# Gate slabs by seven half-block products, and the opening in channel halves

**Profiler page.** The page is one execution under the profiler, slowest core; times in us unless marked ns, Lnnn a source line. Parts: engine busy times, 40 slices in busy tenths (PEclk is TensorE's granted clock), DMA queues, the critical chain, the costliest instruction groups (busy, mean ns, idle before and its releaser), DMA issues.

```text
span 3006.9 us, 49161 instructions
## 1 busy us (share of the span) xinstructions
PE 2977.1 (99%) x17179; PEld 2584.9 (86%) x17179; DVE 1657.6 (55%) x2214; ACT 1048.0 (35%) x1846; POOL 2075.4 (69%) x1583
## 2 busy tenths in 40 slices
PE   7999999999999999999999999999999999999999
PEld 5878978888889988887889998899888878899987
DVE  5753365889178742364347662577523652477631
ACT  4362153121146620232017650366301320166600
POOL 3614575888778887654777887788876546778874
PEclk9999999999999999999999999999999999999999
DMA  5202262322333333331223333333334313333332
GB/s 222 88 29 63 73 236 71 99 98 80 96 99 103 112 89 107 116 106 64 90 98 99 104 97 96 100 107 102 95 96 136 99 56 98 98 99 98 107 90 83
DMA packets 323100, 300.60 MB, mean 100 GB/s; under 512 B 6652, under 2 KB 316924, under 8 KB 319264
## 3 DMA queue, kind: packets, MB, share of 16 engines
q1 hardware_dynamic: 319056, 290.55, 30.5%
q10 hardware_dynamic: 3920, 8.36, 1.0%
HBM read 292.60 MB, written 2.10 MB: 98 GB/s over the span
## 4 chain that ended last, share of the span: by engine, by line
PE 96%; DVE 1%; DMA 1%; ACT 1%; issue 1%; SPq 0%; DVEq 0%; ACTq 0%
PE pm L2641 16%; PE pm L2643 16%; PE pm L2642 16%; PE pm L2770 8%; PE pm L2771 8%; PE pm L2772 8%; PE pa L2641 2%; PE pa L2643 2%; PE pa L2642 2%; PE pm L2720 1%; PE pm L2721 1%; PE pm L2722 1%; PE pm L3041 1%; DMA modraw<-in_w_mod 1%; PE pm L2671 1%; PE pa L3084 1%
## 5 line engine op out<-in xcount | busy, mean ns | idle before, releaser
L776 POOL TENSOR_TENSOR wlo<-raw,whi 128x512 fp32r<-128x512 f32 (+1 forms) x784 | 977.2, 1278 | 16.4
L772 POOL TENSOR_SCALAR whi<-raw 128x2048 fp32r<-128x2048 f32 (+1 forms) x196 | 336.5, 1717 | 699.8 <-PE pm L2643 326.5
L2641 PE MATMUL pm<-hh,whi 128*128 128x512 f32 x1064 | 421.2, 396 | 2.2 <-DVE sil L2408 2.2
L2643 PE MATMUL pm<-hh,wlo 128*128 128x512 f32 x1064 | 414.3, 389 | 0.0
L2642 PE MATMUL pm<-hl,whi 128*128 128x512 f32 x1064 | 414.3, 389 | 0.0
L794 POOL TENSOR_TENSOR wlo<-raw,whi 128x512 fp32r<-128x512 f32 x216 | 288.2, 1335 | 58.6 <-ACT whi L1445 41.1
L2770 PE MATMUL pm<-tsets,whi 128*128 128x256 f32 x1152 | 326.0, 283 | 0.0
L2771 PE MATMUL pm<-tsets,whi 128*128 128x256 f32 x1152 | 326.0, 283 | 0.0
L2772 PE MATMUL pm<-tsets,wlo 128*128 128x256 f32 x1152 | 326.0, 283 | 0.0
L2641 PE MATMUL pm<-uh,whi 128*128 128x512 f32 x836 | 325.4, 389 | 0.0
L2642 PE MATMUL pm<-ul,whi 128*128 128x512 f32 x836 | 325.2, 389 | 0.0
(11 more groups left out here) (549 smaller groups left out, 6755.0 us busy)
## 6 DMA issues: line engine op xcount, KB each, us to landing
raw<-in_w_ffn SPq DMA_DIRECT2D x88, 1024.0 KB, 5.3
raw<-in_w_in SPq DMA_DIRECT2D x61, 1024.0 KB, 5.1
raw<-in_w_ffn SPq DMA_DIRECT2D x64, 704.0 KB, 4.6
raw<-in_w_up SPq DMA_DIRECT2D x22, 1024.0 KB, 5.1
raw<-in_w_out SPq DMA_DIRECT2D x12, 1024.0 KB, 5.1
raw<-in_w_down SPq DMA_DIRECT2D x16, 704.0 KB, 4.6
modbuf<-in_w_mod SPq DMA_DIRECT2D x10, 1024.0 KB, 5.6
modraw<-in_w_mod SPq DMA_DIRECT2D x8, 1024.0 KB, 19.7
```

The lines of the kernel that those rows point to most:

```text
L772: nc.gpsimd.tensor_scalar(h, r, 1.0, 1.0, ALU.mult, ALU.mult).then_inc(hi_done, 1)
L776: last = nc.gpsimd.tensor_tensor(o[:, c], r[:, c], h[:, c].bitcast(F32), ALU.subtract)
L2641: nc.tensor.matmul(out, wh, ah, start=start, stop=False)
L2643: return nc.tensor.matmul(out, wl, ah, start=False, stop=stop)
```

**Starting point.**

| | before |
|---|---|
| time, median of 3 runs (range) | 3009.11 us (3007.6 to 3009.39) |
| the profiled execution's own time | 3008.7 us |
| its span | 3006.9 us, 49161 instructions |
| TensorE (PE) busy | 2977.1 us, 99% |
| weight load (PEld) busy | 2584.9 us, 86% |
| GpSimd (POOL) busy | 2075.4 us, 69% |
| VectorE (DVE) busy | 1657.6 us, 55% |
| ScalarE (ACT) busy | 1048.0 us, 35% |
| granted TensorE clock | 0.999 of full speed |
| chain that ended last | PE 96%; DVE 1%; DMA 1%; ACT 1%; issue 1% |

**Task.**

```python
# first block, start
mod_l = (jax.nn.silu(c) @ w_mod[l] + b_mod[l])[:, None, :]
mod_c = (jax.nn.silu(c_ctx) @ w_mod[l] + b_mod[l])[None, None, :]
sh1, sc1, g1, sh2, sc2, g2 = jnp.split(mod_l, N_MOD, axis=-1)
...
pl = _modulate(_rmsnorm(xl, norm1_w[l]), sh1, sc1) @ w_in[l]
...
# second block, mixing layer l (of 2)
h = rmsnorm(x, g_mix[l])
proj = h @ w_in[l]
q_sb, k_sb, v_sb, q_r, k_r, v_r, g_r, u_p, gate = jnp.split(proj, split_points, axis=-1)
...   # y_sb: stick-breaking attention, y_ret: retention, y_pool: pooling
gates = jax.nn.sigmoid(gate.astype(jnp.float32)).reshape(B, S, N_BRANCHES, D)
merged = (gates[:, :, 0] * (y_sb @ w_branch_sb[l]) + gates[:, :, 1] * (y_ret @ w_branch_ret[l])
          + gates[:, :, 2] * (y_pool @ w_branch_pool[l]))
x = x + merged.astype(x.dtype) @ w_out[l]
```

**Modification.** Three things are done. In the mixing layers, the nine gate slabs of rounds two to four are computed by seven half-block products of 84 matmuls on 256 tokens, with the same helpers as the feed-forward layers; their weight sums are made in the rounds. The sums of the activations (`set_sums`, `set_round`, `set_rest`) are made during the retention stage, in place in `x` after it was scaled by the norm's gain; `x` itself is copied to DRAM before and read back before the output projection adds to it. The merge on VectorE is interleaved with the low parts of the next slab's operands, the branch weights are split in four pieces, and the first round's pool branch goes to `pm` instead of `pa`. In the opening, the modulation weights are loaded, multiplied and turned in two halves of the channels, and the first slab's products over channel blocks 0 to 3 stand ahead of the second half.

```diff
             for dst, name in ((col, "cols"), (ident, "c_ident")):
                 sp.dma_start(dst[:], io[name]).then_inc(const_loaded, 16)
             sp.dma_start(x[:].rearrange("p k t -> p (k t)"), io["xT"]).then_inc(x_loaded, 16)
+
+            wm = io["w_mod"][0].rearrange("(k p) n -> k p n", p=P)
+
+            def mod_columns_of(half, k):
+
+                for_half = [a.rearrange("p (e h c) -> p h e c", e=2, h=2)[:, half] for a in (modraw[k][:], wm[k][:, 0:MOD_W])]
+                sp.dma_start(*for_half).then_inc(mod_loaded[MOD_GROUP[KD * half + k]], 16)
+
+            first_w = raw[0][:].rearrange("p k n -> p (k n)")
+            for k in range(KD):
+                if k == KD - 2:
+                    sp.dma_start(first_w[:, 0:FIRST_K * SLAB], io["w_first"][:, 0:FIRST_K * SLAB]).then_inc(mod_loaded[FIRST_GROUP], 16)
+                mod_columns_of(0, k)
             sp.dma_start(cx[:].rearrange("p k t -> p (k t)"), io["ctxT"]).then_inc(ctx_loaded, 16)
-
-            wm = io["w_mod"][0].rearrange("(k p) n -> k p n", p=P)
             for k in range(KD):
-                sp.dma_start(modraw[k][:], wm[k][:, 0:MOD_W]).then_inc(mod_loaded[MOD_GROUP[k]], 16)
-            sp.dma_start(raw[0][:].rearrange("p k n -> p (k n)"), io["w_first"]).then_inc(raw_loaded[0], 16)
+                mod_columns_of(1, k)
+            sp.dma_start(first_w[:, FIRST_K * SLAB:], io["w_first"][:, FIRST_K * SLAB:]).then_inc(raw_loaded[0], 16)
...
+                    if i == 2:
+                        sp.wait_ge(sq_done, 8 * (NORMS1 + 3 * l + 1) + KD)
+                        sp.dma_start(io["x_kept"], x[:].rearrange("p k t -> p (k t)")).then_inc(x_moved, 16)
...
+                        sp.wait_ge(slab_used, s0 + 25)
+                        for k in range(0, KD, KD // 2):
+                            sp.dma_start(x[:, k:k + KD // 2, :].rearrange("p k t -> p (k t)"), io["x_kept"][:, T * k:T * (k + KD // 2)]).then_inc(x_moved, 16)
...
+            def split_branches(loaded, g, l, j):
+
+                pool.wait_ge(raw_loaded[1], 16 * loaded)
+                r, h, o = (a[1][:].rearrange("p k n -> p (k n)") for a in (raw, whi, wlo))
+                n0 = pieces_before(2 * l) + 4 + 8 * (j - 1)
+                for n, c in enumerate((3, 0, 1, 2)):
+                    c = slice(2 * SLAB * c, 2 * SLAB * c + 2 * SLAB)
+                    if n in (1, 2):
+                        pool.wait_ge(op_used, product_used(2 * l, g, 4 + n))
+                    if n == 3:
+                        pool.wait_ge(slab_used, mix_slab(l) + 13 + 4 * j)
+                    pool.sem_inc(tick, 1)
+                    nc.gpsimd.tensor_scalar(h[:, c], r[:, c], 1.0, 1.0, ALU.mult, ALU.mult).then_inc(first_split, 1)
+                    pool.wait_ge(first_split, n0 + 2 * n + 1)
+                    pool.sem_inc(tick, 1)
+                    nc.gpsimd.tensor_tensor(o[:, c], r[:, c], h[:, c].bitcast(F32), ALU.subtract).then_inc(first_split, 1)
+                pool.wait_ge(first_split, n0 + 8)
+                pool.sem_inc(hi_done, 1)
+                pool.sem_inc(split_done, 1)
+
...
                 s0 = mix_slab(l)
                 for i in range(10):
                     split(s0 + i, i % 2, loads_before(l, 1, i % 2) + i // 2 + 1)
                 n0, n1 = (loads_before(l, 1, b) + 5 for b in range(2))
-                with pool.Fori(0, 4) as j:
-                    split(s0 + 10 + 4 * j, 0, n0 + 1 + 2 * j)
-                    split(s0 + 11 + 4 * j, 1, n1 + 1 + 4 * j)
-                    split(s0 + 12 + 4 * j, 0, n0 + 2 + 2 * j)
-                    split(s0 + 13 + 4 * j, 1, n1 + 4 + 4 * j)
+                split(s0 + 10, 0, n0 + 1)
+                split(s0 + 11, 1, n1 + 1)
+                split(s0 + 12, 0, n0 + 2)
+                split(s0 + 13, 1, n1 + 4)
+                pool.wait_ge(gr_step, 3 * (2 * l) + 1)
+                with pool.Fori(1, 4) as j:
+                    seven_split(0, n0 + 1 + 2 * j, mix_seventh(l, 3 * j - 3), mix_work)
+                    seven_split(1, n1 + 1 + 4 * j, mix_seventh(l, 3 * j - 2), mix_work)
+                    seven_split(0, n0 + 2 + 2 * j, mix_seventh(l, 3 * j - 1), mix_work)
...
+                def set_round(e):
+
+                    act.wait_ge(x_dve, X_DVE * (2 * l + 1) + M_DVE * l + e + 1)
+                    nc.scalar.activation(set_high(e), set_part(x, e), ACT.Copy).then_inc(x_act, 1)
...
+                def opening(j):
+
+                    prepare_first(0, 3 * j - 3, n0 + 1 + 2 * j)
+                    if j > 1:
+                        gate_of(j - 1, 2)
+                    else:
+                        act.wait_ge(pm_free[1], u0 + FILL_USE + 7 + 3)
+                        gate(2)
+                    prepare_second(0, 3 * j - 3)
+                    prepare_third(0, 3 * j - 3)
+                    prepare_fourth(0, 3 * j - 3)
+                    if j == 1:
+                        set_round(X_T2)
+                        set_round(X_T4)
+                        act.wait_ge(gr_step, 3 * (2 * l + 1) + 1)
+                    act.wait_ge(slab_used, s0 + 10 + 4 * j)
+                    prepare_fifth(0, 3 * j - 3)
+                    prepare_last(0, 3 * j - 3)
+
+                def gate_of(j, g):
+
+                    act.wait_ge(pm_free[g % 2], r[g % 2] + g // 2 + 1 + 3 * j)
+                    gate(g)
+
+                for g in range(2):
                     act.wait_ge(pm_free[1], u0 + FILL_USE + 7 + g + 1)
                     gate(g)
-                r = [u0 + n_ for n_ in BRANCH_USE]
-                with act.Fori(1, 4) as j:
+                act.wait_ge(ret_y, RET_HEADS * (l + 1))
+                set_round(X_T3)
+                act.wait_ge(slab_used, s0 + 13)
+                opening(1)
+                for j in range(1, 4):
                     for g in range(3):
-                        act.wait_ge(pm_free[g % 2], r[g % 2] + g // 2 + 1 + 3 * j)
-                        gate(g)
...
+                        if g < 2:
+                            prepare_first(1 - g, m + 1, (n1 + 1 + 4 * j, n0 + 2 + 2 * j)[g])
+                        keep_first(g % 2, m)
+                        if g < 2:
+                            prepare_second(1 - g, m + 1)
+                        if g:
+                            gate_of(j, g - 1)
+                        keep_second(g % 2, m)
+                        if g < 2:
+                            prepare_third(1 - g, m + 1)
+                            prepare_fourth(1 - g, m + 1)
+                            prepare_fifth(1 - g, m + 1)
+                        keep_third(g % 2, m)
+                        if g < 2:
+                            prepare_last(1 - g, m + 1)
+                    if j < 3:
+                        opening(j + 1)
...
+                        v.wait_ge(x_act, xa + KD)
+                        nc.vector.tensor_tensor(q11, q12, q11, ALU.subtract).then_inc(x_dve, 1)
+                        v.wait_ge(x_dve, xd + 1)
+                        nc.vector.tensor_tensor(q12, q22, q12, ALU.subtract).then_inc(x_dve, 1)
+                    else:
+                        v.wait_ge(x_dve, xd + 2)
+                        nc.vector.tensor_tensor(q22, q22, q11, ALU.subtract).then_inc(x_dve, 1)
+                        v.wait_ge(x_dve, xd + 3)
+                        nc.vector.tensor_tensor(q21, q21, q22, ALU.subtract).then_inc(x_dve, 1)
+
+                def set_rest(e):
+
+                    v.wait_ge(x_act, xa + KD + e + 1)
+                    v.wait_ge(x_dve, xd + 4 + e)
+                    nc.vector.tensor_tensor(set_part(xr, e), set_part(x, e), set_high(e).bitcast(F32), ALU.subtract).then_inc(x_dve, 1)
 
                 def sb_heads_out(h):
 
@@ -2558,17 +2791,20 @@
                 decayed(0)
                 decayed(1)
                 sb_last_low()
-                v.wait_ge(pool_scaled, 4 * l + 2)
...
+                def merge_parts(j):
+
+                    p, done = (0, BRANCH_FIRST) if j == 0 else (1, [r[0] + 3 + 3 * j, r[1] + 2 + 3 * j])
+
+                    def first():
+                        v.wait_ge(mg_done, 1 + 4 * l + j)
+                        v.wait_ge(gate_done, g0 + 1 + 3 * j)
+                        v.wait_ge(branch_out, b0 + 1 + 2 * j)
+                        nc.vector.tensor_tensor(mg[:], gates[:, 0], pm[p][:], ALU.mult).then_inc(pm_free[p], 1)
+
+                    def second():
+                        v.wait_ge(gate_done, g0 + 2 + 3 * j)
+                        v.wait_ge(branch_out, b0 + 2 + 2 * j)
+                        nc.vector.tensor_tensor(mt[:], gates[:, 1], pm[1 - p][:], ALU.mult).then_inc(pm_free[1 - p], 1)
+                        v.wait_ge(pm_free[1], done[1])
+                        v.wait_ge(pm_free[0], done[0])
+                        nc.vector.tensor_tensor(mg[:], mg[:], mt[:], ALU.add).then_inc(mix_sum, 1)
+
+                    def third():
+                        v.wait_ge(mix_sum, m0 + 1 + 3 * j)
+                        v.wait_ge(gate_done, g0 + 3 + 3 * j)
```

(197 more changed lines are left out.)

396 lines of the change are left out of this document (186 added, 210 removed).

**Effect.** The kernel needs nearly the same time, 0.45% more.

The changed kernel takes 3021.97 us (median of 5 runs, 3020.79 to 3022.96), against 3009.11 us before. The ratio is 1.0045, with a 95% interval of 1.0033 to 1.0057: it is 12.9 us slower.

What follows compares the result with a forecast made beforehand. TensorE, busy in 99% of the span, was taken as the bound. 3009 - 14 (gate slabs) - 4 (opening) + 5 (waits given back) = 2996 us, leaned down to 2994 because waits may be hidden; range 2985 to 3004 us.

Steps and rivals of the forecast that it cites:

- The opening: First slab, which waits for all modulation weights: 5 us gained by splitting, less about 1 us for queued weights, so 4 us.
- half of these products move into the wait: First slab's products, 37.99 to 50.7 us: with half the channels scaled earlier, half move into the initial wait, 5 us gained.
- The 1 us allowed for weights ahead in the queue: Start of the kernel: half a megabyte of weights now ahead in the load queue costs about 1 us.
- The gate slabs: Mixing layers: each of 18 slabs goes from 10.7 to 10.0 us, or from 10.9, saving 12 to 16 us.
- The waits given back: Mixing layers: 0.5 us at each of six places between slabs and 1 us per layer in retention, 5 us lost.
- The wait that was named: Between slabs, the seventh product waits for VectorE's low part and first addition behind the merge: 0.5 us at six places.
- The 1 us per layer allowed for the retention stage: Retention stage: VectorE gets eight more operations there, costing 1 us per layer.
- The way to the other side: Each seven-product slab waits about 2 us for operands: 36 us against 18 gained, about 3027 us; slower by over 0.2%: 0.05.

**Why the forecast of 2994 us was wrong, point by point.**

**The main cause.** The change made the kernel 12.9 us slower in two places. With the opening alone put back and the mixing layers as changed, the kernel took 3010.94 us, only 3.3 us more than before; the opening's split costs 9 to 10 us. The mixing layers cost the other 3 by the medians (ratio 1.0009, 0.9999 to 1.0019): what their shorter slabs gain is used up by new waits at the stage's entry, at its rounds and at its end, and by the lower clock behind the first of them.

**The opening, forecast 4 us gained: wrong by some 13 us, and the step that failed is "half of these products move into the wait".** The forecast put no price on what the second half needs before it can follow. In the trace of the change the first half's products did move, from 37.99 to 33.76 us. But in the program's order TensorE does the first half's products and only then, from 39.41 us, the second half's modulation, which before ran while the loads came in and left one block for the end. So modulation, copies, turn and scales stood between the halves, 12.9 us from 39.41 to 52.29, and the slab ended at 59.5 us instead of 50.7: 4.2 us won at the start, 12.9 lost between the halves, and the slab's products took as long as before within 0.2 us. The 1 us allowed for weights ahead in the queue didn't show: no modulation product waited for a load.

Two parts of the gap are measured. Halving the modulation's row groups didn't halve its time: on two groups 32 products took 7.06 us, where on four they had taken 3.84 us before; with four groups on half the columns each, a half took 3.66 us, and the kernel was 5.5 us ahead in the traces (that one is of its fastest run; 2.7 us by the medians against before, with intervals that overlap). A sum over the context's squares stood ahead of the last blocks and waited for VectorE; moving it behind the turn brought another 2.7 us in the traces. The lower clock behind the gap is no third part: the second half's products took 7.2 us, where the first half's took 5.6, but together that is 12.9 us, and the whole slab took 12.7 before, when it too started at the lower clock. With both mended the slab ended at 51.3 us, no earlier than with no split, and the kernel took 3013.17 us, 5.5 more than before. What the split gave was lost again because the chain of small steps is now run twice. Whether products that only fill the gap, such as both kernels issue in the first wait, would have kept the clock up was not tried.

**The gate slabs, forecast 12 to 16 us gained: right.** The distance between two evictions of gate slabs by VectorE fell from 10.88 to 10.08 us, 0.80 us for each of 18 slabs, 14.4 us in all.

**The waits given back, forecast 5 us (0.5 at each of six places where a slab follows a merge, 1 per layer in the retention stage): the right kind, and three times too small.** The wait that was named, the seventh product behind the merge, came at four of the six places with 0.5 us each. What was missed is the first round. The diff moves its pool branch from `pa` to `pm[0]`, the bank of the next slab, so its eviction (VectorE's operation that reads the result and frees the bank) came onto the path, with two other VectorE operations ahead of it: 3.6 us of waiting per layer. Behind that wait 25 products ran at the lower clock in the first layer, 2.2 us more (25 times 210 - 120 ns), and 16 in the second, 1.6 us more (3.51 us for 16). A third wait, 1.4 us per layer, comes at the end: the first slab of the output projection is split late on GpSimd, whose branch weights are now done in pieces between other waits. In the first layer these add up: 3.6 + 2.2 + 2 x 0.5 + 1.4 = 8.2 us against 9 x 0.80 = 7.2 us gained, so 1.0 us lost; the trace has 2.3 us lost from the last eviction ahead of the entry to the last addition to `x`, and about 1.3 us of that is not itemised. The second layer, with 7.6 us of these against the same 7.2, loses 1.4 us in all. The 1 us per layer allowed for the retention stage didn't show: there the trace keeps its distance of 8.9 us to the one before until the last eviction ahead of the entry.

That the entry wait was for the bank is shown: with the opening as before and the eviction moved ahead of the two low parts, the wait fell to 1.5 us, the clock stayed at full speed, and the kernel took 3006.57 us, 4.4 less than with the old order and level with before (ratio 0.9997). In its trace 5.4 of the 7.2 us per layer still go to waits: 1.5 at the entry, 1.5 at the first slab's seventh product, 0.5 at two later ones and 1.4 at the end. Their removal was not tried, and what takes the rest is open.

**The way to the other side, "each seven-product slab waits about 2 us for its operands", didn't happen.** 12 of the 18 slabs wait for nothing in the trace, and four wait 0.5 us. The loss came from the opening and, in the mixing layers, mostly from one bank.

**What to carry to other kernels.**

When a stage is split so that its first part can start early, write down each engine's order of work: a chain of short steps that ran once under the loads is run twice, and on each engine the second run stands behind the first part's work in the program. When a diff moves a result to another bank, look for the next user of that bank and count everything that the evicting engine does before the eviction. Of nine gains of 0.8 us, 7.2 in a layer, one wait of 3.6 us and the lower clock behind it (2.2 us) took 5.8, so look at the entry into a faster stage before you count its gain.

**What the runs showed of the hardware.**

- Float32 matmuls with 32 output rows and 512 columns were issued every 120 ns (as the trace lists them) on four groups of output rows in turn, and every 219 ns on two; with 256 columns on four groups, every 57 ns. One half's modulation took 7.06 us on two groups and 3.66 us on four.
- A wait of 3.6 us in a stream of dense products was followed by products at the lower clock, 25 in the first layer of the changed kernel and 16 in the second, and the same was seen in both layers with the opening put back; a wait of 1.5 us in the same place was not.
